# Down projection by token: column halves side by side, h, gains and y laid out by token

**Profiler page.** How to read it: one execution, slowest core, us unless ns; L and a number is a source line. 1 busy time by engine, 2 the same in 40 slices (tenths; PEclk the granted TensorE clock), 3 DMA queues, 4 the chain that set the end, 5 groups by cost and what they waited for, 6 DMA issues and landing times.

```text
span 971.6 us, 9482 instructions; the slowest of 8 cores (965.1 to 971.6 us)
## 1 busy us (share of the span) xinstructions
PE 795.0 (82%) x3816; PEld 359.2 (37%) x3816; DVE 245.6 (25%) x545; ACT 206.6 (21%) x370; POOL 29.1 (3%) x60
## 2 busy tenths in 40 slices
PE   4899999988999999999878667767767677666675
PEld 1677555555544555556323222212222212111111
DVE  1661562412267232221211211111111111000001
ACT  2441332323332232232000121111111111000000
POOL 1000000112000000001000000000000000000000
PEclk9999999999999999999999999999899999999998
DMA  8999999999999999999999999999999999999992
GB/s 261 320 343 340 329 331 342 315 300 346 307 333 342 339 342 339 339 340 332 344 335 343 320 335 340 344 333 342 336 338 334 346 335 338 339 339 338 338 345 96
DMA packets 47876, 318.14 MB, mean 327 GB/s; under 512 B 5824, under 2 KB 6287, under 8 KB 11480
## 3 DMA queue, kind: packets, MB, share of 16 engines
q1 hardware_dynamic: 46168, 312.12, 95.7%
q0 software_dynamic: 1664, 5.41, 1.7%
HBM read 315.69 MB, written 1.82 MB: 327 GB/s over the span
## 4 chain that ended last, share of the span: by engine, by line
DMA 52%; PE 42%; DVE 2%; SPq 2%; ACT 1%; issue 1%; DVEq 0%
DMA w_raw<-in_w_pairs 42%; PE bank L632 41%; DMA w_raw_more<-in_w_pairs 7%; DMA w_raw<-in_w 4%; SPq L596 1%; PE bank L635 1%; DVE w_lo L1182 1%; SPq L588 0%; ACT w_hi L969 0%; SPq L601 0%; DVE mem_row_rms L1244 0%; DVE score L1419 0%; DVE top L1417 0%; ACT L1043 0%; DVE h_tokens L1500 0%
## 5 line engine op out<-in xcount | busy, mean ns | idle before, releaser
L632 PE MATMUL bank<-w_raw,x_own_gained 128*45 128x512 f32 x672 | 162.5, 610 | 10.1 <-DMA w_raw<-in_w 10.0
L632 PE MATMUL bank<-w_raw,h_gained 128*45 128x512 f32 x468 | 117.7, 617 | 54.3 <-DMA w_raw<-in_w_pairs 54.3
L1182 DVE TENSOR_TENSOR w_lo<-w_raw,w_hi 128x1024 fp32r<-128x1024 f32 (+1 forms) x75 | 88.9, 1188 | 227.2 <-ACT w_hi L969 226.6
L969 ACT CAST w_hi<-w_raw 128x1024 fp32r<-128x1024 f32 (+1 forms) x75 | 76.0, 1016 | 198.3 <-DMA w_raw<-in_w_pairs 144.7
L632 PE MATMUL bank<-w_raw,y_product 128*43 128x512 f32 x268 | 66.7, 615 | 29.3 <-DMA w_raw<-in_w_pairs 29.2
L632 PE MATMUL bank<-w_hi,x_hi 128*128 128x512 f32 (+2 forms) x192 | 74.6, 389 | 9.0 <-DVE w_lo L1182 8.3
L1326 DVE SCALAR_TENSOR_TENSOR conv<-u,conv_cols,conv 128x43 f32<-128x43 f32 x88 | 17.3, 259 | 229.5 <-ACTq L1063 229.5
L632 PEld LDWEIGHTS bank<-w_raw,h_gained 128*45 128x45 f32 x468 | 24.6, 122 | 134.2 <-DMA w_raw<-in_w_pairs 103.5
L632 PEld LDWEIGHTS bank<-w_raw,x_own_gained 128*45 128x45 f32 x672 | 37.1, 121 | 89.6 <-issue 78.6
L632 PE MATMUL bank<-w_hi,x_lo 128*128 128x512 f32 (+2 forms) x192 | 70.1, 365 | 0.0
L632 PE MATMUL bank<-w_lo,x_hi 128*128 128x512 f32 (+2 forms) x188 | 68.6, 365 | 0.0
(11 more groups left out here) (292 smaller groups left out, 774.5 us busy)
## 6 DMA issues: line engine op xcount, KB each, us to landing
w_raw<-in_w_pairs SPq DMA_DIRECT2D x232, 1024.0 KB, 19.6
w_raw_more<-in_w_pairs SPq DMA_DIRECT2D x26, 1024.0 KB, 21.6
w_raw_late<-in_w_pairs SPq DMA_DIRECT2D x22, 1024.0 KB, 24.4
w_raw<-in_w SPq DMA_DIRECT2D x19, 512.0 KB, 18.8
w_raw<-in_w SPq DMA_DIRECT2D x8, 344.0 KB, 18.2
x_raw<-in_xT SPq DMA_DIRECT2D x2, 1024.0 KB, 21.9
mem_raw<-in_memT SPq DMA_DIRECT2D x3, 512.0 KB, 17.9
cache_mem_kT<-in_cache_mem_kT POOLq DMA_DIRECT2D x1, 1024.0 KB, 11.8
```

The source lines that it names most:

```text
L632: return pe.matmul(out, lhsT, rhs, start=first, stop=last)
L969: act.copy(whi[:, n % NH, 0:FLOATS[u]], raw_of(u)).then_inc(s.w_hi, 1)
L1182: dve.tensor_tensor(lo_of(u), raw_of(u), f32(whi[:, n % NH, 0:FLOATS[u]]), ALU.subtract).then_inc(s.w_lo, 1)
```

**Starting point.**

| what | value |
|---|---|
| time, median of 3 runs (lowest to highest) | 967.49 us (966.93 to 967.54) |
| profiled execution: own time, span of its slowest core | 973.38 us, 971.6 us |
| TensorE busy | 795.0 us (82%) |
| VectorE, ScalarE busy | 245.6 us (25%), 206.6 us (21%) |
| weight queue's share of the 16 DMA engines | 95.7% |
| chain of waits: DMA, TensorE | 52%, 42% |
| ScalarE eviction of a down bank, 107x512 (L1012) | 597 ns |
| ScalarE eviction scaled by row, 109x512 (L1016) | 688 ns |
| sum over features by TensorE in the tail (L632, x2) | 0.57 us |
| issue of the two stores of y by the queue's engine | 0.82 us |
| store of y, 172.0 KB each: issue to landing | 1.9 us |

**Task.**

```python
h = x + merged @ w_out
u = rmsnorm(h, g_ffn) @ w_up                  # 2048 -> 2 x 5632
c = causal_conv3(u) + conv_b                  # depthwise
gate, val = split(c)
z = h + (silu(gate) * val) @ w_down           # 5632 -> 2048
y = z * rsqrt(mean(z * z) + 1e-6) * g_final
```

**Change tried.** Down projection becomes two jobs of 1024 columns. For each feature tile the same stationary operand is used for columns of the even groups of 128 (rows 0 to 42) and of the odd groups (rows 64 to 106), so each bank holds finished sums, with tokens on rows. h is turned to this layout by 16 matmuls during the up projection, and the last norm's gains are spread over rows with 4 matmuls. VectorE adds h out of PSUM, ScalarE squares and sums along the row, one matmul adds the two halves of a token, and the norm works on 107 x 1 values. y is stored by token.

```diff
-             + mixed(own("out", 4) + own("up", 2 * FB) + own("down", 4, FF // P), []))
+             + mixed(own("out", 4) + own("up", 2 * FB) + own("down", 2, FF // P), []))
...
+            if j.name == "down":
+                put(j.last, ("z", j))
+                put(j.last + 2, ("z_sums", j.i))
+                continue
...
-    for n in range(3):
-        put(job("down", n).last + 6, ("z_sums", n))
-    put(job("down", 3).first, ("root_table", 0))
-    put(job("down", 3).last + 2, ("z_sums", 3), ("rms", 5), ("finish", 0))
+    put(job("up").last + 4, ("h_back", 0))
+    for q in range(4):
+        put(job("up", 2).last + 4 * q, ("gain_rows", q))
+    put(job("down", 1).units[30], ("root_table", 0))
+    put(job("down", 1).last + 2, ("rms", 5), ("finish", 0))
...
             for n in range(2):
-                sp.wait_ge(s.z_out, n + 1)
-                sp.dma_start(o["y"][:, 8 * n:8 * n + 8, :], zg[:, 8 * n:8 * n + 8, :]).then_inc(s.out_y, 16)
+                sp.wait_ge(s.z_out1 if n else s.z_out0, 1)
+                sp.dma_start(o["y"][:, n, :], zg[0:HF, n, :]).then_inc(s.out_y, 16)
...
             def z_sums(n):
                 pe.wait_ge(s.z_square, n + 1)
-                last = mm(M[1][:, 0:RF], ones, zsum[:, n, :], n == 0, n == 3)
-                if n == 3:
+                last = mm(M[2][0:HF, 0:1], comb[0:HF, :], zsum[0:HF, n:n + 1], n == 0, n == 1)
+                if n:
                     last.then_inc(s.summed, 1)
+            def h_back(_):
+                pe.wait_ge(s.inv, 5)
+                pe.wait_ge(s.h_gain, 4)
+                for k in range(KT):
+                    i, e, f = k // 8, k // 4 % 2, k % 4
+                    last = mm(M[i][e * ODD:e * ODD + RF, f * P:f * P + P], hT[:, k, HALO:R], ident)
+                last.then_inc(s.h_turned, 1)
+            def gain_rows(q):
+                if q == 0:
+                    pe.wait_ge(s.h_rows, 1)
+                pe.wait_ge(s.gain_diag, q + 1)
+                i, e = q // 2, q % 2
+                mm(M[i][e * ODD:e * ODD + RF, :], ones[:, 0:RF], gdiag[:, q % 2, :, :].rearrange("p f t -> p (f t)")).then_inc(s.gain_psum, 1)
...
+            def z_part(j):                         # ScalarE
+                act.wait_ge(s.z_new, j.i + 1)
+                if j.i:
+                    act.wait_ge(s.z_square, 1)
+                act.activation(zsq[0:HF, :], z[0:HF, j.i, :], ACT.Square, accum_out=zsum[0:HF, j.i:j.i + 1]).then_inc(s.z_square, 1)
+            def finish(_):                         # ScalarE
+                act.wait_ge(s.inv, 6)
+                act.wait_ge(s.z_gained, 1)
+                act.activation(zg[0:HF, 0, :], zg[0:HF, 0, :], ACT.Identity, scale=vf[0:HF, 2, :]).then_inc(s.z_out0, 1)
...
-                elif j.name == "down":
-                    dve.wait_ge(s.turned, j.n + 1)
-                    dve.tensor_tensor(z[:, four, :], hT[:, four, HALO:R], heads(TB[:, 0:4 * RF], 4), ALU.add).then_inc(s.t_read, 1)
-                    dve.wait_ge(s.t_read, j.n + 1)
-                    own_.did(dve.tensor_tensor(zsq[:, four, :], z[:, four, :], z[:, four, :], ALU.mult))
-                    own_.settle()
-                    dve.tensor_reduce(zsum[:, j.i, :], zsq[:, four, :].rearrange("p k t -> p t k"), AX.X, ALU.add).then_inc(s.z_square, 1)
-                    dve.tensor_tensor(zg[:, four, :], z[:, four, :], over_tokens(gcols[:, 3, four], RF), ALU.mult).then_inc(s.z_gained, 1)
...
+            def z_part(j):                         # VectorE
+                dve.wait_ge(s.w_used, j.last + 1)
+                dve.wait_ge(s.h_rows, 1)
+                dve.scalar_tensor_tensor(z[0:HF, j.i, :], G[j.banks[0]][0:HF, :], 0.5, hrow[0:HF, j.i, :], ALU.mult, ALU.add).then_inc(s.z_new, 1)
+                dve.wait_ge(s.z_new, j.i + 1)
+                dve.wait_ge(s.gain_rows, 1)
+                dve.tensor_tensor(zg[0:HF, j.i, :], z[0:HF, j.i, :], grow[0:HF, j.i, :], ALU.mult).then_inc(s.z_gained, 1)
             def finish(_):                         # VectorE
-                dve.wait_ge(s.z_gained, 4)
-                for n in range(2):
-                    half = zg[:, 8 * n:8 * n + 8, :]
-                    dve.tensor_tensor(half, half, vf[:, 2, :].unsqueeze(1).broadcast_to([P, 8, RF]), ALU.mult).then_inc(s.z_out, 1)
+                dve.wait_ge(s.z_gained, 2)
+                dve.tensor_scalar(zg[0:HF, 1, :], zg[0:HF, 1, :], vf[0:HF, 2, :], None, ALU.mult).then_inc(s.z_out1, 1)
```

More of the change, by code:

```diff
@@ L72 @@
 INPUTS = ("br0", "br1", "br2")
-SIDES = ("cq", "aq", "mq", "mo", "g") + INPUTS
+SIDES = ("cq", "aq", "mq", "mo", "g", "down") + INPUTS
 class Job:
@@ L390, in __init__ @@
         self.u_in, self.gate_tanh, self.y_new = sem("u_in"), sem("gate_tanh"), sem("y_new")
-        self.z_square, self.z_gained, self.z_out, self.pad, self.out_mem = (
-            sem("z_square"), sem("z_gained"), sem("z_out"), sem("pad"), sem("out_mem"))
+        self.z_new, self.z_square, self.z_gained, self.z_out0, self.z_out1, self.pad, self.out_mem = (
+            sem("z_new"), sem("z_square"), sem("z_gained"), sem("z_out0"), sem("z_out1"), sem("pad"), sem("out_mem"))
+        self.h_turned, self.h_rows, self.gain_diag, self.gain_psum, self.gain_rows = (
+            sem("h_turned"), sem("h_rows"), sem("gain_diag"), sem("gain_psum"), sem("gain_rows"))
         self.out_k, self.out_v, self.out_idx, self.out_m, self.x_lo, self.out_states, self.out_conv = (
@@ L441, in layer @@
         r = Region(XM, XM + 3 * UC * 4)
-        z, zsq, zg, vf = r("y_sum", [KT, RF]), r("y_square", [KT, RF]), r("y_gained", [KT, RF]), r("y_rms", [3, RF])
-        zsum = r("y_square_sum", [4, RF])
+        z, zsq, zg, vf = r("y_sum", [2, NC]), r("y_square", [NC]), r("y_gained", [2, NC]), r("y_rms", [3, 1])
+        zsum = r("y_square_sum", [2])
         r = Region(XM + 4 * UC * 4, KV)
@@ L498, in layer @@
         over = Region(at, r.off)
+        hrow, grow = over("h_rows", [2, NC]), over("final_gain_rows", [2, NC])
+        over = Region(at, r.off)
         sq, sq_part = over("squares", [4, T]), over("square_part", [T])
@@ L506, in layer @@
         over = Region(at, r.off)
+        gdiag = over("gain_on_diagonal", [2, 4, P])
+        over = Region(at, r.off)
         cp, cpT, crow = over("c_probs", [NMEM]), over("c_probsT", [2, P]), over("c_values", [256])
@@ L511, in layer @@
         II = consts[0:HB, 2 * P:2 * P + R]
-        II42 = r("combine_ffn", [RF])
+        comb = r("combine_ffn", [HF])
         ropeo, ropec = r("rope_own", [2, 24]), r("rope_tokens", [2, 2, 24])
@@ L537, in layer @@
         ROWS = [HB if j.name != "down" else HF for j in OWN]
-        SCALE = {"br0": 0.25, "br1": 0.5, "br2": 0.5, "out": 1.0, "down": 0.5}
+        SCALE = {"br0": 0.25, "br1": 0.5, "br2": 0.5, "out": 1.0}
         SPLIT_NO = {u: n for n, u in enumerate(u for j in JOBS if j.kind != "own" for u in j.units)}
@@ L660, in own_unit @@
                     pe.wait_ge(s.merged, n // 4 + 1)
-                if n % 2 == 0 and j.i == 0 and j.name in ("up", "down"):
-                    pe.wait_ge(s.h_gain if j.name == "up" else s.y_new, n // 2 + 1)
+                if n % 2 == 0 and j.i == 0 and j.name == "up":
+                    pe.wait_ge(s.h_gain, n // 2 + 1)
+                if n % 4 == 0 and j.i == 0 and j.name == "down":
+                    pe.wait_ge(s.y_new, n // 4 + 1)
                 pe.wait_ge(raw_in[LANDS[u]], 16 * TIMES[u])
@@ L745, in turn @@
                     pe.wait_ge(s.consts_in, 16)
-                m, w, both = (HF, RF, II42[0:HF, :]) if j.name == "down" else (HB, R, II)
+                m, w, both = HB, R, II
                 if j.name == "up":
@@ L941, in a_state @@
                 mm(M[b][:, 0:P + 1], kt[:, 1, k], vt[:, 1, h, 0:P + 1], False, True).then_inc(s.state_psum, 1)
-            stages = {"sums": sums, "z_sums": z_sums, "turn": turn, "c_back": c_back, "c_scores": c_scores, "c_turn": c_turn, "c_values": c_values,
+            stages = {"sums": sums, "z_sums": z_sums, "h_back": h_back, "gain_rows": gain_rows, "turn": turn, "c_back": c_back, "c_scores": c_scores, "c_turn": c_turn, "c_values": c_values,
                       "gate_rows": gate_rows, "index_key": index_key, "keys": keys, "index": index, "q_scores": q_scores,
@@ L993, in rms @@
             def rms(i):
-                v, n = ((v1, HB), (vr, P), (vm_, P), (vx, P), (v2, HB), (vf, P))[i]
+                v, n = ((v1, HB), (vr, P), (vm_, P), (vx, P), (v2, HB), (vf, HF))[i]
                 act.wait_ge(s.var, i + 1)
@@ L1000, in root_table, with h_back, gain_rows @@
                 act.activation(v2[0:HB, 1, :], v2[0:HB, 0, :], ACT.Sqrt)
+            def h_back(_):
+                act.wait_ge(s.h_turned, 1)
+                for i in range(2):
+                    last = act.copy(hrow[0:HF, i, :], M[i][0:HF, :])
+                last.then_inc(s.h_rows, 1)
+            def gain_rows(q):
+                if q < 3:
+                    return
+                act.wait_ge(s.gain_psum, 4)
```

(42 more changed lines are left out.)

**Forecast.** The prediction took the weight stream as the bound, with only the tail changing: 1.53 + 0.45 - 0.11 = 1.9 us, less 0.1 for larger stores, leaves 1.8 us gained, so 965.7 us, range 963.8 to 967.6.

**Outcome.** New time over old: 1.0166, so slower.

| | before | after |
|---|---|---|
| time, median of 4 runs (lowest to highest) | 967.51 us (966.93 to 967.94) | 983.79 us (983.12 to 985.22) |
| ratio to before, 95% interval | | 1.0166 [1.0152, 1.018] |
| profiled execution: own time, span of the slowest core | 973.38 us, 971.6 us | 983.12 us, 981.3 us |

What follows compares the result with a forecast made beforehand.

Steps and rivals of the forecast that it cites:

- Bound by the weight stream, and this part should not move: Down projection: waits for `w_raw` set the pace; same weight bytes and as many 512-column matmuls, so no change in time.
- 3.63 us from the last matmul to the norm become 2.1: Tail, last matmul to first `y_rms` operation: sum from PSUM 0.746 us, square 0.60 plus 0.187, sum matmul 0.50, with hops 2.1.
- The norm on one column takes 1.35 us instead of 1.80: Tail, last norm up to first scaling: five steps on one column, modelled on h's norm, 1.35 us with the hop; saves 0.45.
- Scaling on two engines, but the stores are issued by one queue: 0.11 us lost: Tail, after the norm: parallel scaling about 0.65 us, issues 0.41 us each; second store starts after 1.06 us instead of 0.95.
- Rows of 2 KB make the stores a little larger, for which I take off 0.1: Final y stores: rows of 2 KB make them a little larger, costing 0.1 us of the 1.9 us gain.
- The strongest way to slower: the last weights land later, 968.2 us: End of weight stream: reordered slot reuse delays last weights one queue place, 2.48 us; slower by over 0.2% had chance 0.11.

**Why the prediction was wrong.**

The prediction was 965.7 us, 1.8 us faster, with 0.11 for slower; measured were 983.79 us, 16.3 us slower. The main cause is the store of y. The change made its source 107 rows high, and 107 is a prime: the rows of a store are dealt out evenly, so that one DMA engine of sixteen had to move all 2 x 107 packets one after another, at 26 GB/s and about 80 ns each. From the first issue to the end of the program it took 20.1 us, where the 128 rows of before had taken 2.8 us. Three runs on another chip, each compared with the kernel before there, show the cause. With the store alone widened to 112 rows (16 x 7) it took 3.6 us and the kernel the time of before, ratio 1.0004 [0.9992, 1.0015]; the changed kernel had 1.0166 [1.0152, 1.018]. With 107 rows and each store one contiguous block in memory it took 20.1 us again, ratio 1.0186 [1.0168, 1.0204], so the gaps between the rows are not the cause. With 118 rows (2 x 59) it took 12.5 us, ratio 1.0095 [1.0076, 1.0113], with two engines at work. The Trainium skill, "DMA: Bandwidth & Descriptors", section "Why a DMA increments its semaphore by 16 and not by 1", states the rule: the split is over the largest number of engines up to 16 that divides the slowest dimension of both access patterns. The traces agree in all three cases met here: 107 rows showed a DMA share of 0.07 (one engine), 118 rows 0.13 (two), and 112 rows 0.75 on average and 0.96 at its height (sixteen).

Point by point:

- "Bound by the weight stream, and this part should not move." Right in the rate: between 500 and 940 us of the span, DMA moved 338 GB/s before and 340 after, and from the arrival of the last pair to the last matmul it took 2.80 us in both. The matmuls added for h and the gains took 2.5 and 4.2 us of TensorE there, and the stream did not slow down. That the last matmul did not come later is not shown. Behind it, to the end of the core, lie 8.7 to 8.8 us before and 24.0 to 24.1 us after on all eight cores, 15.3 us more, and the time grew by 16.3 us (14.7 to 17.4 by the interval).
- "3.63 us from the last matmul to the norm become 2.1." Right in kind, better in size: 1.92 us. Eviction, turn, square and reduction were replaced by one VectorE pass out of PSUM (0.69 us), one ScalarE square with its accumulator read (together 0.73 us), and a matmul of 0.36 us, put at 0.50.
- "The norm on one column takes 1.35 us instead of 1.80." Right: 1.26 us. (The model for it, the norm of h, has six operations and not five; the times from 560.0 to 561.2 us cover all six.)
- "Scaling on two engines, but the stores are issued by one queue: 0.11 us lost." Right in size. The scaling took 0.72 us on ScalarE, put at 0.65, and the first issue came 0.75 us after the norm instead of 0.55; the second began about 1.1 us after it, instead of about 1.0. All in all the first issue came 3.93 us after the last matmul, and 5.98 us before: 2.05 us won up to there.
- "Rows of 2 KB make the stores a little larger, for which I take off 0.1." This step failed. It priced the store by its size (214 KB instead of 172 KB) and took for granted that as many engines would carry it as before. It was 17.2 us longer. With 107 rows the count of rows decides and not the bytes: the kernel before, cut to 107 of its 128 rows, stored 16% less and became slower by 1.45% [1.17, 1.73].
- Even without that, the term was too small. With 112 rows the two stores took 3.6 us from issue to end, 0.8 us more than before; of the 2.05 us won, 1.3 us are left in the trace (1.0 to 1.2 on most cores). The time of that kernel shows no gain (between 0.08% faster and 0.15% slower). An estimate from these numbers: with 1.1 us won behind the last matmul and a time that changed by -0.8 to +1.5 us, the last matmul came 0.3 to 2.6 us later than before. What delays it stays open.
- "The strongest way to slower: the last weights land later, 968.2 us." This is not what made the loss: the kernel with 112 rows has the same order of the slots and is as fast as before. But the small rest, about 1 us, lies ahead of the last matmul, where this rival acts, and no run here put the old order of the slots back, so it is not ruled out as the cause of that rest.

What could have been read from the diff: the last transfer of the program, which nothing hides, went from `zg[:, ...]` (128 rows) to `zg[0:HF, ...]` with HF = 107. The profile before had a number that shows what hangs on it: 1.9 us from issue to landing for 172 KB, 93 GB/s with latency included, which is more than three times what one engine moved here (26 GB/s).

**What to carry to other kernels.**

Count the rows of each transfer that nothing hides, the last store above all: 107 rows went through one DMA engine, 118 through two, 112 and 128 through sixteen, so what counts is a divisor of the row count, and not its size. A multiple of 16 is the safe choice. If the count is a bad one, add rows that are dropped later (112 for 107 cost nothing that could be measured against the kernel before, and gave back the 16 us) or cut the transfer otherwise. A layout that shortens the computing in the tail has to be judged together with the store that it leads to.

**What the runs showed of the hardware.**

- One DMA engine moved 2 KB packets at 26 GB/s, about 80 ns each, and 1376 byte packets at 23 GB/s, about 60 ns each; two engines moved 2 KB packets at 50 GB/s.
- A store came with 16 small packets at 112 and 128 rows, with two at 118 and with one at 107, the number of engines that its DMA share shows. In these traces the count of packets under 512 B behind the norm, divided by the two stores, tells how many engines a store used.
- The issue of the two stores by the queue's engine took 1.68 us with 107 rows in after (up to 1.82 us on other cores), and 0.82 us with 112 or 128 rows; the same 107 rows with smaller packets in the kernel before took 1.19 us, and 118 rows 0.78 us.
- Contiguous or not, rows 4 KB apart or one block of 214 KB: 20.1 us from issue to end both times, no difference.
